# Reordering the start-up loads of an eight-core encoder trunk: norm rows, lambda vectors and tables behind the first weight chunks

## Chip, cores and metric

One Trainium2 chip, eight of its cores. Every core runs the same program on its own slice of the work; nothing is exchanged between them. The time of a run is the device time of the slowest core, in microseconds.

## Reference

A two-layer bidirectional encoder is run on two request batches (256 and 512 tokens of width 1024) with shared weights, all in float32. Cut to what matters here:

```python
def encoder_layer(x, layer_idx, ...):
    h = rms_norm(x, attn_norm, NORM_EPS)
    proj = h @ w_in                                   # 1024 -> 2304
    q_g, k_g, v_g, q_d, k_d, v_d = jnp.split(proj, SPLITS, axis=-1)
    q_g = axial_rope(rms_norm(q_g, gqa_q_norm)); k_g = axial_rope(rms_norm(k_g, gqa_k_norm))
    o_g = gqa_attention(q_g, k_g, v_g)                # 8 query heads, 2 key/value heads
    q_d, k_d = rope(q_d), rope(k_d)
    lam = exp(sum(lq1 * lk1)) - exp(sum(lq2 * lk2)) + lambda_init
    o_d = diff_attention(q_d[..., 0, :], q_d[..., 1, :], k_d[..., 0, :], k_d[..., 1, :], v_d, lam)
    o_d = rms_norm(o_d, diff_sub_norm, DIFF_NORM_EPS) * (1 - lambda_init)
    x = x + concat([o_g, o_d]) @ w_out
    h = rms_norm(x, ffn_norm, NORM_EPS)
    gate, up = split(h @ w_gate_up)
    return x + (silu(gate) * up) @ w_down
```

## The kernel before, in words

Each core holds 512 tokens as four row tiles t = 0..3 of 128 tokens and computes one of them to the end: in layer 0 it works on all four tiles, in layer 1 the queries, the output projection and the feed-forward part are computed for one tile only. Every float32 product is made of three matmuls: both operands are split into a high and a low part, and hi*hi, hi*lo and lo*hi are added up in PSUM (`mm3`, lines 1364 to 1366).

The weights stream through in chunks of 512 KB, in a fixed order (`STREAM`). Chunk n is loaded by SyncE into one of six raw buffers (line 504), its high part is made on ScalarE (`high(n)`, line 651) and its low part on VectorE (`low(n)`, line 933). There are four split buffers while a layer projects, so the split of chunk n waits until TensorE has done with chunk n-4, and the load of chunk n+6 waits for `low(n)`.

Layer 0 projects in five groups: G_KV (key and value of the grouped heads, two chunks of 256 columns, numbers 0 and 1), G_Q (chunks 2 to 5), G_DQ (6 to 9), G_DK (10 to 13) and G_DV (14 to 17). In each group TensorE goes through the chunks, and within a chunk through the four tiles. `ITEMS` lists these (group, chunk) steps, and every engine's program walks the same list by hand-written order: `split_beside` issues the split of the chunk that lies three ahead, so in step (G_KV, 0) ScalarE and VectorE split chunk 3, in step (G_KV, 1) chunk 4, and so on. Only after that, at the last chunk of a group, do they read the group's results out of PSUM (`read_projection`). That order matters: ScalarE copies the G_KV results (line 726) behind `high(3)` and `high(4)`, so it does so only when chunks 3 and 4 have landed. G_Q's tiles 2 and 3 are accumulated in the PSUM banks that G_KV's tiles 0 and 1 occupied, so TensorE waits at (G_Q, 0) for those copies.

The q and k heads are normed with a root mean square whose power is taken on GpSimd (lines 553, 555), scaled on VectorE (line 1048) and rotated on VectorE (`rotate`, lines 1104 to 1118). TensorE transposes the rotated units of a group (line 1408) two chunks into the next one: G_KV's behind the tiles of (G_Q, 2), G_Q's behind the tiles of (G_DQ, 2). ScalarE copies them out (`copy_qkT`, line 697).

The start. SyncE issues the loads of the input rows x0 to x3, the identity and the first weight chunks; between chunk 1 and chunk 2 it loads the lambda vectors (256 KB, one row to all partitions) and a small table, and between chunk 2 and chunk 3 the q and k gains, the gain of the sub-norm and the rotation tables (512 KB). GpSimd loads the norm gains of the next two norms (512 KB each, one row to all partitions) as soon as the four rows are normed (line 548). A row tile is squared and summed on ScalarE (line 668), its inverse root is taken on GpSimd, VectorE multiplies it out (`normed_row`, line 950), TensorE transposes it (line 1391), ScalarE and VectorE write its two parts (lines 687, 979). Behind the fourth row VectorE runs `lambdas` (lines 996 to 1018): product, sum, an Exp on ScalarE (line 847), and eight small instructions on two numbers per partition. Behind the split of chunk 3 it runs `layer_constants` (lines 1024, 1029), which multiplies the rotation tables by the q and k gains.

Of the kernel before, what the change touches and what calls it, by code (L numbers as in the profile page):

```python
# [19 lines left out]
ALU = mybir.AluOpType  # L20
ACT = mybir.ActivationFunctionType
# [6 lines left out]
T = 4  # L28
# [183 lines left out]
def build(nc, x_seq, w_in, w_out, gqa_q_norm, gqa_k_norm, lam_vectors, sub_gains, gains, w_gate_up, w_down,  # L212
          ident_c, rope_c, laminit_c, y):
    ctx = ExitStack()
    with ctx:
# [123 lines left out]
        ms_half_done = Signal("ms_half_done")  # L339
        h_half_ready = Signal("h_half_ready")  # L340
        h_ready = Signal("h_ready")
        h_tr = Signal("h_tr")
# [142 lines left out]
        def _(sp):  # L485
# [21 lines left out]
            def load_lambdas():  # L507
                sp.dma_start(lam_in[:, :, :, :].rearrange("p i l d -> p (i l d)"),
                             row(lam_vectors.rearrange("i l d -> (i l d)"))).then_inc(lam_loaded.sem, 16)
                sp.dma_start(laminit[:, :, :], laminit_c).then_inc(laminit_loaded.sem, 16)  # L510

            def load_constants():
                for i, src in enumerate((gqa_q_norm, gqa_k_norm)):
                    sp.dma_start(qk_gain[:, i, :, :].rearrange("p l d -> p (l d)"),
                                 row(src.rearrange("l d -> (l d)"))).then_inc(const_loaded.sem, 16)
                sp.dma_start(sub_all[:, :], sub_gains).then_inc(const_loaded.sem, 16)
                sp.dma_start(rope[:, :, :, :], rope_c).then_inc(const_loaded.sem, 16)
# [6 lines left out]
            load_x(3)  # L524
            load_weights(1)
            load_lambdas()
            load_weights(2)
            load_constants()
            for n in range(3, CHUNKS):
                load_weights(n)  # L530
            e = norm_event(L, 0, 0)
            for c, ready in enumerate((h_half_ready.at(0, 1), h_ready.at(0, e))):
# [8 lines left out]
        def _(pool):  # L541
# [56 lines left out]
            for l in range(L):  # L598
                nq = NQ[l]
                for t in range(T):  # L600
                    row_rms(l, 0, t)
                if l == 0:
                    load_gain(1)

                pool.wait_ge(h_ready.sem, h_ready.at(0, norm_event(l, 0, T - 1)))
                load_gain(2 * l + 2)
                for (g, t), n in NORMED[l].items():
                    heads = PROJ[g][3]
                    b = n % 2
                    if n >= 2:  # L610
                        pool.wait_ge(scaled.sem, scaled.at(l, n - 2))
                    inverse_rms(l, n, hss[:, b, 0:heads], hss_done, hms[:, b, 0:heads], hms_done,
                                hrstd[:, b, 0:heads], hrstd_done, eps_col[:, 0:heads])
                if l == 0:
                    split_pair(l, 0)
                    split_pair(l, 1)
# [21 lines left out]
        def _(act):  # L638
# [193 lines left out]
            for l in range(L):  # L832
                nq = NQ[l]
                if l == 0:
                    row_squares(0, 0, 0)
                    row_squares(0, 0, 1)
                    transposed_high(0, 0, 0)
                    high(0)
                    row_squares(0, 0, 2)
                    transposed_high(0, 0, 1)  # L840
                    row_squares(0, 0, 3)
                    for t in range(2, T):
                        transposed_high(0, 0, t)
                        high(t - 1)

                    act.wait_ge(lam_step.sem, 2)
                    act.activation(lam_exp[:, :, :], lam_sum[:, :, :], ACT.Exp).then_inc(lam_exp_done.sem, 1)

                for g, c, _, before, behind in ITEMS[l]:
                    split_beside("in", l, g, c)  # L850
                    for u in before + behind:
                        copy_qkT(l, *u)
                    if c == KT // PROJ[g][2] - 1:

# [73 lines left out]
        def _(dve):  # L928
# [11 lines left out]
            def normed_row(l, m, t):  # L940
# [6 lines left out]
                else:  # L947
                    dve.wait_ge(first_gain_spread.sem, 2)
                row_gain = gain[:, i % 2, :] if i else bank[:, 4:6, :].rearrange("p b c -> p (b c)")
                dve.scalar_tensor_tensor(h_row[:, e % T, :], x[:, t, :], rstd[:, e % T:e % T + 1], row_gain,  # L950
                                         ALU.mult, ALU.mult).then_inc(h_ready.sem, 1)
# [39 lines left out]
            def lambdas():  # L991

                dve.wait_ge(lam_loaded.sem, 16)
                dve.wait_ge(laminit_loaded.sem, 16)
                pairs = lam_in[:, :, :, :].rearrange("p (s a) l d -> p s a (l d)", a=2)
# [18 lines left out]
                dve.wait_ge(lam_step.sem, 7)  # L1014
                dve.wait_ge(const_loaded.sem, 16 * 4)
                dve.tensor_scalar(map_scale[:, :], lam_s[:, 1, :], MAP_SCALE, None, ALU.mult)
# [3 lines left out]
            def layer_constants(l):  # L1020

                for i in range(2):
                    g = qk_gain[:, i, l, :]
# [216 lines left out]
            for l in range(L):  # L1240
                nq = NQ[l]
                if l == 0:
# [7 lines left out]
                    for t in range(2, T):  # L1250
                        transposed_low(0, 0, t)
                        low(t - 1)
                    lambdas()

                for g, c, rotated, before, behind in ITEMS[l]:
                    split_beside("in", l, g, c)
                    for u in before if l else []:
                        heads_low(l, *u)
                    for u in rotated:
                        rotate(l, *u)  # L1260
                    for u in behind if l else []:
                        heads_low(l, *u)
                    if g == G_KV and c == 0:
                        layer_constants(l)
# [96 lines left out]
        def _(pe):  # L1361
# [18 lines left out]
            def transpose_rows(l, m, t, halves=range(2)):  # L1380
                e = norm_event(l, m, t)
                for b in halves:
                    if len(halves) == 1 and b == 0:
                        pe.wait_ge(h_half_ready.sem, h_half_ready.at(0, 0))
# [506 lines left out]
```

## Time and profile before

| | us |
|---|---|
| time, median of 3 runs (lowest to highest) | 868.16 (867.73 to 869.52) |
| time of the profiled execution | 871.49 |
| span of its slowest core, core 5 | 869.6 |
| spans of its eight cores | 859.8 to 869.6 |
| TensorE busy on core 5 | 832.6 |
| VectorE, ScalarE, GpSimd busy on core 5 | 524.8, 405.7, 90.6 |

The profile is that of one execution, on its slowest core. A time is the longest core's; a span runs from a core's first instruction to its last, and 1.89 us lie outside it. "Busy" counts the time in which an engine executes; the time that it waits is listed with what released it. The granted clock is the share of TensorE's full clock (2.4 GHz) that it was given. Line numbers are those of the kernel before.

### The profile page before, as it was taken

How to read it: one execution, taken by the hardware profiler on the slowest of the kernel's cores; microseconds unless marked ns; L12 is line 12 of the kernel's file. 1: busy time of each engine (PE TensorE's matmuls, PEld its weight loads, DVE VectorE, ACT ScalarE, POOL GpSimd, SP SyncE). 2: the span in 40 equal slices, each digit the busy share in tenths (PEclk: the TensorE clock that was granted, in tenths of full speed). 3: DMA queues.
4: the chain of work that ended last, by engine and by line, in shares of the span. 5: the costliest groups of instructions: out<-in, count | busy, mean ns of one | idle time of the engine just before them, and what ended most of it. 6: DMA issues, size and time to landing. Idle time of an engine off the chain costs nothing.

```text
span 869.6 us, 12584 instructions; the slowest of 8 cores (859.8 to 869.6 us)
## 1 busy us (share of the span) xinstructions
PE 832.6 (96%) x5046; PEld 685.6 (79%) x5046; DVE 524.8 (60%) x752; ACT 405.7 (47%) x714; POOL 90.6 (10%) x154
## 2 busy tenths in 40 slices
PE   7699999998999999999999999999999999799996
PEld 5587887876788988888888888888889786678885
DVE  5456559999835644343343343334268699799995
ACT  6253337888823522212212212212136438688883
POOL 2124001218421000000000000000011000300000
PEclk9799999999999999999999999999999999899999
DMA  8833230000022543333333333323114614699990
GB/s 200 253 101 88 83 96 26 3 2 2 2 81 90 131 136 98 97 89 105 98 89 104 97 90 105 96 92 103 49 48 143 206 64 147 219 302 322 322 332 27
DMA packets 85580, 102.99 MB, mean 118 GB/s; under 512 B 3473, under 2 KB 53009, under 8 KB 85522
## 3 DMA queue, kind: packets, MB, share of 16 engines
q1 hardware_dynamic: 84944, 100.09, 37.5%
q0 software_dynamic: 576, 2.10, 0.8%
q8 instruction: 40, 0.66, 0.3%
q14 instruction: 18, 0.15, 0.1%
q10 hardware_dynamic: 2, 0.00, 0.0%
HBM read 101.65 MB, written 0.52 MB: 117 GB/s over the span
## 4 chain that ended last, share of the span: by engine, by line
PE 79%; DVE 12%; DMA 3%; ACT 2%; issue 2%; SPq 2%; POOL 1%; DVEq 0%; POOLq 0%; ACTq 0%
PE bank L1364 15%; PE bank L1366 14%; PE bank L1365 14%; PE bank L1613 9%; PE bank L1614 9%; PE bank L1615 9%; PE bank L1469 3%; DVE neg_max L1123 3%; DMA w_raw<-in_w_in 3%; DVE probT L1144 2%; PE bank L1461 2%; DVE w_lo L933 1%; DVE stage L1139 1%; PE bank L1456 1%; PE bank L1408 1%
## 5 line engine op out<-in xcount | busy, mean ns | idle before, releaser
L651 ACT ACTIVATE w_hi<-w_raw 128x1024 fp32r<-128x1024 f32 x161 | 169.0, 1060 | 312.9 <-PE bank L1366 149.9
L933 DVE TENSOR_TENSOR w_lo<-w_raw,w_hi 128x1024 fp32r<-128x1024 f32 x161 | 194.6, 1224 | 159.7 <-ACT w_hi L651 157.7
L1364 PE MATMUL bank<-w_hi,hT 128*128 128x512 f32 (+1 forms) x448 | 173.2, 387 | 8.5 <-ACT stage L726 7.2
L1366 PE MATMUL bank<-w_hi,hT 128*128 128x512 f32 (+1 forms) x448 | 168.7, 377 | 0.0
L1365 PE MATMUL bank<-w_lo,hT 128*128 128x512 f32 (+1 forms) x448 | 168.4, 376 | 0.0
L1613 PE MATMUL bank<-hT,w_hi 128*128 128x512 f32 (+1 forms) x368 | 140.0, 381 | 0.1
L1614 PE MATMUL bank<-hT,w_hi 128*128 128x512 f32 (+1 forms) x368 | 139.8, 380 | 0.0
L1615 PE MATMUL bank<-hT,w_lo 128*128 128x512 f32 (+1 forms) x368 | 139.8, 380 | 0.0
L1364 PEld LDWEIGHTS bank<-w_hi,hT 128*128 128x128 f32 x448 | 86.3, 193 | 24.2 <-ACT stage L726 7.6
L1366 PEld LDWEIGHTS bank<-w_hi,hT 128*128 128x128 f32 x448 | 86.1, 192 | 15.4
L1365 PEld LDWEIGHTS bank<-w_lo,hT 128*128 128x128 f32 x448 | 86.4, 193 | 13.6
L1364 PE MATMUL bank<-w_hi,actT_hi 128*128 128x512 f32 x220 | 85.9, 391 | 0.2 <-DVE actT_lo L1225 0.2
L1366 PE MATMUL bank<-w_hi,actT_lo 128*128 128x512 f32 x220 | 85.6, 389 | 0.0
L1365 PE MATMUL bank<-w_lo,actT_hi 128*128 128x512 f32 x220 | 85.6, 389 | 0.0
L1613 PEld LDWEIGHTS bank<-hT,w_hi 128*128 128x128 f32 x368 | 69.2, 188 | 13.5 <-DVE hT L979 0.4
L1615 PEld LDWEIGHTS bank<-hT,w_lo 128*128 128x128 f32 x368 | 69.2, 188 | 13.1
L1614 PEld LDWEIGHTS bank<-hT,w_hi 128*128 128x128 f32 x368 | 69.2, 188 | 13.0
L1469 PEld LDWEIGHTS bank<-v,probT 128*128 128x128 f16 x1200 | 50.1, 98 | 15.6 <-issue 7.3
L1469 PE MATMUL bank<-v,probT 128*128 128x64 bf16 (+1 forms) x1200 | 55.6, 202 | 4.9 <-DVE probT L1144 4.1
L1238 DVE TENSOR_TENSOR x<-x,bank 128x512 f32<-128x512 f32 x48 | 32.8, 686 | 44.7 <-PE bank L1366 44.7
L747 ACT ACTIVATE stage<-bank,neg_max 128x512 f32<-128x512 f32 x80 | 54.4, 690 | 8.9 <-DVE neg_max L1123 8.8
L1123 DVE TENSOR_REDUCE neg_max<-bank 128x2 f32<-128x1024 f32 x40 | 48.4, 1215 | 0.9 <-PE bank L1456 0.9
(119 smaller groups left out, 933.7 us busy)
## 6 DMA issues: line engine op xcount, KB each, us to landing
w_raw<-in_w_gate_up SPq DMA_DIRECT2D x75, 512.0 KB, 5.0
w_raw<-in_w_down SPq DMA_DIRECT2D x37, 512.0 KB, 4.8
w_raw<-in_w_in SPq DMA_DIRECT2D x36, 512.0 KB, 4.3
w_raw<-in_w_out SPq DMA_DIRECT2D x13, 512.0 KB, 4.1
stage<-in_w_gate_up SPq DMA_DIRECT2D x7, 512.0 KB, 6.5
x<-in_w_gate_up SPq DMA_DIRECT2D x6, 512.0 KB, 9.9
x<-in_w_down SPq DMA_DIRECT2D x6, 512.0 KB, 9.1
x<-in_x_seq SPq DMA_DIRECT2D x4, 512.0 KB, 7.5
```

Source lines behind the costliest of these rows:

```text
L651: act.activation(w_hi[SPLIT_SLOT[n]][:, :], w_raw[RAW_SLOT[n]], ACT.Copy).then_inc(w_hi_done.sem, 1)
L747: act.activation(prob[:, b, h, :], bank[:, 2 * b + h, :], ACT.Exp, bias=neg_max[:, b, h:h + 1], accum_out=row_sum[:, e % ROWS, h:h + 1]).t ...
L933: dve.tensor_tensor(w_lo[s][:, :], w_raw[RAW_SLOT[n]], w_hi[s][:, :].bitcast(F32), ALU.subtract).then_inc(w_lo_done.sem, 1)
L1123: dve.tensor_reduce(neg_max[:, b, :], bank[:, 2 * b:2 * b + 2, :], AX.X, ALU.max, negate=True).then_inc(max_done.sem, 1)
L1238: dve.tensor_tensor(xs, xs, bank[:, down_bank(g, c, t), :], ALU.add).then_inc(down_added.sem, 1)
L1364: pe.matmul(out, a_hi, b_hi, start=first, stop=False)
L1365: pe.matmul(out, a_hi, b_lo, start=False, stop=False)
L1366: return pe.matmul(out, a_lo, b_hi, start=False, stop=last)
L1469: last = pe.matmul(out, probT[:, b, a, k, :], v[i][:, k, vcol:vcol + width], start=(k, a, i) == terms[0], stop=(k, a, i) == terms[-1])
L1613: pe.matmul(o, hi[:, k, :], a_hi, start=k == 0, stop=False)
L1614: pe.matmul(o, hi[:, k, :], a_lo, start=False, stop=False)
L1615: last = pe.matmul(o, lo[:, k, :], a_hi, start=False, stop=k == KT - 1)
```

## The change

Five edits, all in the first part of layer 0:

- SyncE's order of loads: chunks 2 and 3 follow chunk 1 directly, then come the q and k gains and the rotation tables, then chunks 4, 5 and 6, and behind chunk 6 the lambda vectors, their table and the gain of the sub-norm.
- GpSimd loads the gains of the next two norms behind the head norms of G_KV and G_Q instead of behind the four row norms; its wait for the fourth normed row goes in layer 0.
- `lambdas` moves on VectorE from behind the fourth row into step (G_Q, 2), behind the split of chunk 7; the Exp moves on ScalarE into the same step, behind the split of chunk 7 and behind the copies of G_KV's four transposed units. It waits for two small loads instead of one, and no longer for the tables.
- `layer_constants` moves in layer 0 from step (G_KV, 0) into step (G_Q, 0), behind the split of chunk 5, and waits there for the tables.
- The first row is multiplied out in two halves, with a signal each, and TensorE transposes the first half on the first signal.

```diff
@@ sync: load_lambdas, load_constants, order of loads
                 sp.dma_start(laminit[:, :, :], laminit_c).then_inc(laminit_loaded.sem, 16)
+                sp.dma_start(sub_all[:, :], sub_gains).then_inc(laminit_loaded.sem, 16)
...
-                sp.dma_start(sub_all[:, :], sub_gains).then_inc(const_loaded.sem, 16)
                 sp.dma_start(rope[:, :, :, :], rope_c).then_inc(const_loaded.sem, 16)
...
-            load_weights(1)
-            load_lambdas()
-            load_weights(2)
+            for n in range(1, 4):
+                load_weights(n)
             load_constants()
-            for n in range(3, CHUNKS):
+            for n in range(4, CHUNKS):
                 load_weights(n)
+                if n == RAW:
+                    load_lambdas()
@@ gpsimd
-                if l == 0:
-                    load_gain(1)
-
-                pool.wait_ge(h_ready.sem, h_ready.at(0, norm_event(l, 0, T - 1)))
-                load_gain(2 * l + 2)
+                if l:
+                    pool.wait_ge(h_ready.sem, h_ready.at(0, norm_event(l, 0, T - 1)))
+                    load_gain(2 * l + 2)
                 for (g, t), n in NORMED[l].items():
...
                 if l == 0:
+                    load_gain(1)
+                    load_gain(2)
                     split_pair(l, 0)
@@ scalar
-                    act.wait_ge(lam_step.sem, 2)
-                    act.activation(lam_exp[:, :, :], lam_sum[:, :, :], ACT.Exp).then_inc(lam_exp_done.sem, 1)
                 for g, c, _, before, behind in ITEMS[l]:
                     split_beside("in", l, g, c)
                     for u in before + behind:
                         copy_qkT(l, *u)
+                    if l == 0 and (g, c) == (G_Q, 2):
+                        act.wait_ge(lam_step.sem, 2)
+                        act.activation(lam_exp[:, :, :], lam_sum[:, :, :], ACT.Exp).then_inc(lam_exp_done.sem, 1)
@@ vector: normed_row
+                if e == 0:
+                    for c in range(2):
+                        cols = slice(c * COLS, (c + 1) * COLS)
+                        dve.scalar_tensor_tensor(h_row[:, 0, cols], x[:, 0, cols], rstd[:, 0:1], row_gain[:, cols],
+                                                 ALU.mult, ALU.mult).then_inc(
+                                                     (h_ready if c else first_half_ready).sem, 1)
+                    return
@@ vector: lambdas, layer_constants, order
-                dve.wait_ge(laminit_loaded.sem, 16)
+                dve.wait_ge(laminit_loaded.sem, 16 * 2)
...
-                dve.wait_ge(const_loaded.sem, 16 * 4)
...
             def layer_constants(l):
+                dve.wait_ge(const_loaded.sem, 16 * 3)
...
-                    lambdas()
                 for g, c, rotated, before, behind in ITEMS[l]:
                     split_beside("in", l, g, c)
...
+                    if l == 0 and (g, c) == (G_Q, 0):
+                        layer_constants(l)
+                    if l == 0 and (g, c) == (G_Q, 2):
+                        lambdas()
                     for u in rotated:
                         rotate(l, *u)
...
-                    if g == G_KV and c == 0:
+                    if l and g == G_KV and c == 0:
                         layer_constants(l)
@@ tensor: transpose_rows
-                    if len(halves) == 1 and b == 0:
+                    if e == 0 and b == 0:
+                        pe.wait_ge(first_half_ready.sem, 1)
+                    elif len(halves) == 1 and b == 0:
                         pe.wait_ge(h_half_ready.sem, h_half_ready.at(0, 0))
```

## Rows read from the trace of the kernel before

**Rows 1.** The page's first part, core 5: busy us, share of span, instructions.
```profile
PE 832.6 (96%) x5046; PEld 685.6 (79%) x5046; DVE 524.8 (60%) x752; ACT 405.7 (47%) x714; POOL 90.6 (10%) x154
```

**Rows 2.** Spans and mean granted clock by core.
```profile
core 0: 861.6 us, clock 0.996
core 1: 864.2 us, clock 0.994
...
core 3: 862.3 us, clock 0.996
...
core 5: 869.6 us, clock 0.989
core 6: 866.0 us, clock 0.994
core 7: 865.5 us, clock 0.992
```

**Rows 3.** Timeline, core 5, TensorE: start, duration, instruction [idle before, releaser].
```profile
21.90 0.39 PE L1364 MATMUL bank<-w_hi,hT 128*128 128x256 f32 x1 [0.36 <-DVE hT L979]
...
39.29 0.79 PE L1364 MATMUL bank<-w_hi,hT 128*128 128x512 f32 x1 [7.18 <-ACT stage L726]
```

**Rows 4.** Timeline, core 5, ScalarE: the split of chunk 4.
```profile
37.58 1.06 ACT L651 ACTIVATE w_hi<-w_raw 128x1024 fp32r<-128x1024 f32 x1 [2.62 <-DMA w_raw<-in_w_in]
```

**Rows 5.** Stretches, core 5: length, busy by engine, granted clock, DMA share, GB/s.
```profile
0.00:14.00 14.00, 7.95 (x23) 4.89 (x24) 4.89 (x5) 7.63 (x12) 3.08 (x13) 1.00 0.84 230
14.00:26.00 12.00, 11.64 (x85) 11.41 (x85) 10.14 (x17) 5.76 (x10) 2.02 (x5) 1.00 0.82 133
14.00:38.00 24.00, 17.75 (x123) 16.69 (x122) 13.15 (x27) 7.24 (x12) 2.02 (x5) 0.93 0.86 214
16.00:18.00 2.00, 2.00 (x14) 1.98 (x13) 1.88 (x3) 0.75 (x2) 0.99 (x2) 1.00 0.41 85
32.00:34.00 2.00, 0.11 (x1) 0.00 (x0) 0.00 (x0) 0.10 (x1) 0.00 (x0) 1.00 0.96 337
36.00:44.00 8.00, 4.71 (x11) 3.74 (x12) 5.99 (x22) 5.00 (x18) 3.44 (x8) 0.50 0.74 259
```

**Rows 6.** Line 1408, TensorE, cores 3, 5, 6, 7: first and last start.
```profile
L1408 PE MATMUL bank<-ident,stage x88: 270/272/329, 42.3 to 709.4; 128*128 128x128 f32 x88
...
L1408 PE MATMUL bank<-ident,stage x88: 270/272/329, 51.5 to 718.8; 128*128 128x128 f32 x88
...
L1408 PE MATMUL bank<-ident,stage x88: 270/272/328, 47.0 to 714.1; 128*128 128x128 f32 x88
...
L1408 PE MATMUL bank<-ident,stage x88: 270/272/328, 46.0 to 713.1; 128*128 128x128 f32 x88
```

**Rows 7.** Timelines, TensorE, cores 3, 6, 7, 1, 4, in this order.
```profile
22.70 0.39 PE L1364 MATMUL bank<-w_hi,hT 128*128 128x256 f32 x1 [0.36 <-DVE hT L979]
...
23.30 0.39 PE L1364 MATMUL bank<-w_hi,hT 128*128 128x256 f32 x1 [0.43 <-DVE hT L979]
...
22.60 0.39 PE L1364 MATMUL bank<-w_hi,hT 128*128 128x256 f32 x1 [0.36 <-DVE hT L979]
...
34.92 0.79 PE L1364 MATMUL bank<-w_hi,hT 128*128 128x512 f32 x1 [2.31 <-ACT stage L726]
...
33.60 0.50 PE L1364 MATMUL bank<-w_hi,hT 128*128 128x512 f32 x1 [1.77 <-ACT stage L726]
```

**Rows 8.** Timeline, core 5, VectorE: second row, lambda chain, split of chunk 8.
```profile
9.73 1.28 DVE L950 SCALAR_TENSOR_TENSOR stage<-x,rstd,bank 128x1024 f32<-128x1024 f32 x1 [1.73 <-POOL rstd L555]
...
22.92 0.42 DVE L996 TENSOR_TENSOR qkT<-qkT 128x256 f32<-128x256 f32 x1
...
24.85 0.17 DVE L1013 RECIPROCAL lam_s<-lam_s 128x2 f32<-128x2 f32 x1
...
58.23 1.23 DVE L933 TENSOR_TENSOR w_lo<-w_raw,w_hi 128x1024 fp32r<-128x1024 f32 x1 [5.50 <-ACT w_hi L651]
```

**Rows 9.** Timeline, core 5, TensorE: transposes of the third rotated unit of G_Q.
```profile
78.30 0.66 PE L1408 MATMUL bank<-ident,stage 128*128 128x128 f32 x4 [0.20 <-DVE stage L1118]
```

More of the change, by code:

```diff
@@ L340, in build @@
         h_half_ready = Signal("h_half_ready")
+        first_half_ready = Signal("first_half_ready")
         h_ready = Signal("h_ready")
```

## Prediction, made before the changed kernel was run

> **What bounds the kernel now.** I read the table of busy times first: TensorE is busy for 832.6 of core 5's 869.6 us [rows 1], so only its waits and its slow-clock stretches can be won. Second, the spans of all cores, because the slowest core is the time: core 5 ends at 869.6, the next, core 6, at 866.0, and core 3 at 862.3 [rows 2], although all run one program. Third, TensorE's timeline on core 5 and the one long wait in it: before 39.29 it stands 7.18 us, released by ScalarE's copy of the first G_KV unit [rows 3]. ScalarE could not copy because in its order the split of chunk 4 comes first, and that one had itself waited for the chunk's load until 37.58 [rows 4]. From there to TensorE's restart it takes 39.29 - 37.58 = 1.71 us. Fourth, the stretches: while it stood the granted clock fell, to 0.50 over 36 to 44 us, which is the 1.2 GHz level [rows 5].
>
> Fifth, what this costs on each core, counted between two points of TensorE's program that all cores pass: the last wait for a transposed row (point 1) and the first transposes of rotated units (point 2, the first start of line 1408). Core 3 takes 42.3 - 22.70 = 19.6 us, core 5 51.5 - 21.90 = 29.6, core 6 47.0 - 23.30 = 23.7, core 7 46.0 - 22.60 = 23.4 [rows 3, 6, 7]. Core 3 is the one almost without the wait, so core 5 loses 10.0 us there (7.18 of standing, 2.8 of slow clock), core 6 4.1, core 7 3.8. From point 2 to the last use of the same line all four need the same, 667.1 to 667.3 us [rows 6]: nothing of the loss is made up later, and nothing else separates the cores until there.
>
> **The change part by part.** *Loads ahead of chunk 4.* The wait ends with the landing of chunk 4, and it hurts only if ScalarE starts that split later than 39.29 - 7.18 - 1.71 = 30.4 us. In the new order the bytes to move up to and with chunk 4 are four rows (2.10 MB), the identity (0.07), five chunks (2.62), the two q and k gains (0.13) and the tables (0.52): 5.44 MB. By 14 us core 5 has moved 230 x 14 = 3.22 MB [rows 5], and up to there the order is unchanged, so 2.22 MB are left. What leaves the queue ahead of it: 0.26 MB of lambda vectors, two tiny tables, and on GpSimd's queue 1.05 MB of norm gains. The trace doesn't show at which rate the new mix would run, so I bound it. At the fastest stretch (32 to 34 us, 337 GB/s) chunk 4 is there at 20.6; at the rate of the slow stretch 14 to 26 us (133 GB/s) at 30.7; at the mean of 14 to 38 us (214 GB/s) at 24.4 [rows 5]. I take the mean, since it holds both weight loads and one-row-to-all loads, as the new mix does. All three lie at or under 30.4, so core 5's wait goes, the slow end leaving 0.3 us, less than the 1.77 us after which core 4 still ran its next matmul at 0.50 us, where 2.31 us on core 1 led to 0.79 [rows 7]. What is next late is nothing on the loads: the split of chunk 4 must then wait for TensorE to leave chunk 0, just behind point 1, which is earlier than 24.4.
>
> *What that gives by core.* Spans less the loss: core 5 869.6 - 10.0 = 859.6, core 6 866.0 - 4.1 = 861.9, core 7 865.5 - 3.8 = 861.7. Core 1 has at least its 2.31 us wait to lose, 864.2 - 2.3 = 861.9; cores 0, 2 and 4 end at 861.6 or earlier as it is [rows 2, 7]. Core 3 has nothing to lose: it becomes the slowest, with 862.3.
>
> *Lambda chain.* Its first two instructions (0.42 us for the product [rows 8], the sum alike) fall, in step (G_Q, 2), into VectorE's wait for the split of chunk 8, 5.50 us long on core 5 [rows 8]. The rest starts where ScalarE would have started that split: the chain from the product to the reciprocal lasted 25.02 - 22.92 = 2.1 us, less 0.9 for the first two leaves 1.2 for the Exp and five small instructions, and three more of that size add 0.3. So VectorE is free 1.5 us after the point from which the split needed 1.06 and a handover, 1.1 in all: the low part of chunk 8 comes 0.4 us later. Behind it in VectorE's order stand the head norms of G_Q, then GpSimd's powers, then the rotations, and TensorE already waits 0.20 us for the third rotated unit [rows 9]. There is no slack, so I charge 0.4 us on every core, with 0 (if the late Exp finds a gap) and 2.4 (the whole chain uncovered) as its ends. The wait for the lambda loads themselves costs nothing: another 1.31 MB (chunks 5 and 6, lambda vectors) behind chunk 4 land by 30.6 at 214 GB/s and by 40.6 at 133; VectorE needs them just ahead of point 2, at about 42.
>
> *Edits with one answer.* `layer_constants` (two passes over the tables) comes before the rotations of G_KV instead of before its head norms; its cover is that VectorE reads G_KV some microseconds earlier, and the rotated units are needed only at point 2. The norm gains are issued behind the powers for G_Q; GpSimd then has nothing to do until the rotated G_Q units are there, and they are first used behind the whole attention, while six raw buffers let chunks land several steps ahead. Without that cover it would be their share of the transfers, 1.05 MB at 214 GB/s = 4.9 us. SyncE's next wait, for `low(1)`, hides the issue of the three moved small loads.
>
> *First row in halves.* The first half can be transposed about 0.6 us earlier, half of the 1.28 us pass. But VectorE's low part of row 0 stands behind the pass over row 1, which starts at 9.73 when GpSimd delivers it [rows 8]; TensorE's next work needs that low part. I take 0, with -0.6 and +0.1 (one more instruction) as ends.
>
> *Sum.* 862.3 + 0.4 = 862.7 us of span for core 3, against 869.6. With the 871.49 - 869.6 = 1.89 us outside the span: **864.6 us**. The profiled 871.49 lies above all three timed runs (867.73 to 869.52). Core 6 with 866.0 + 1.89 = 867.9 is close to the median 868.16, so I read core 5's long wait as that execution's bad luck and leave 864.6 unscaled; the expected gain against the median is 3.6 us, 0.4%. If instead the whole execution was 3.3 us slow, it is 861.3.
>
> **The rivals.** *B, only bytes count.* The slow stretch belongs to the weights too, and chunk 4 comes earlier only by the 1.31 MB taken out ahead of it at the fastest rate: 1.31 / 0.337 = 3.9 us, so 33.7 on core 5, a wait of 3.3 us and, as on core 6, some 1.8 us of slow clock (4.1 less its wait of about 2.3, like core 1's). Core 5 then ends at 859.6 + 5.1 + 0.4 = 865.1 at least, and with the 0.6 us by which a slower handover could stretch it, 865.7: 867.0 to 867.6. For it: the high rates at 32 us. Against it: the 85 GB/s at 16 to 18 us, just when the lambda vectors and the tiny table pass [rows 5]. The Trainium skill's page "DMA: Bandwidth & Descriptors", section "Specifications", puts a core's share of HBM at about 358 GB/s; by that figure (an estimate) the taken-out bytes are worth 3.7 us, nearly the same as B, and the 85 to 133 GB/s rows show transfers far below that limit.
>
> *C, slower.* The place is again chunk 4: with the small loads gone, eight cores read the same weight chunks in step and all run at the rate of the worst stretch, 85 GB/s [rows 5]. Then 2.22 MB take 26.1 us, chunk 4 lands at 40.1, core 5 waits 9.7 us and loses 2.8 to the clock: 859.6 + 12.5 + 0.4 + 1.89 = 874.4. It decides from a rate of 2.22 / 23.6 = 94 GB/s down. Against it: 337 GB/s was reached with weights and gains in flight.
>
> *D, the new waits cost clock.* The whole lambda chain (2.4 us) ends up ahead of G_Q's transposes, TensorE waits that long on every core, and the clock falls as behind core 6's wait (1.8): 862.3 + 4.2 + 1.89 = 868.4. The rows speak against it: 1.77 us of waiting on core 4 cost no visible clock [rows 7]. "TensorE: Matmul & The Clock Gate" in the Trainium skill (Part 1) tells of a kernel in which frequent short idling between groups of matmuls made the clock swing between its two levels; by that rule D would come about, and the rows of core 4 do not agree with it.
>
> *E, it does nothing.* The other cores' traffic, not this core's order, sets when chunk 4 lands: 868.16 + 0.4 = 868.6.
>
> **How the numbers follow.** A (forecast) 0.68, B 0.17, C 0.05, D 0.05, E 0.05. A measurement of this kernel tells 0.2% (1.7 us) from no change, so faster means under 866.4: A, 0.68. B, D and E are within it: 0.27. C is slower: 0.05. The range goes from A with the slow-execution reading, 861.3, to B's upper end, 867.6: A and B hold 0.85.
>
> **What would show it.** In the changed kernel's profile: the 7.18 us wait before (G_Q, 0)'s third tile is gone on all cores, and point 1 to point 2 takes 19.6 us everywhere (A right); ScalarE starts the split of chunk 4 near 24 us (33 would be B, 40 C). TensorE's wait for the third rotated unit of G_Q is about 0.6 us instead of 0.20, clock 1.00 (2.4 and a lower clock would be D). The eight spans lie within 4 us, core 3's kind of end (862 to 863) the latest. Wrong would be: a new wait at the lambda loads, or cores whose ends stay spread over 10 us.

## The result and the profile after

The changed kernel took 864.84 us (median of six), against 868.06 us for the kernel before in the same set; the ratio is 0.995, its 95% interval 0.9935 to 0.9966. The forecast was 864.6 us. In two of the six executions the cores of one die ran at a lower clock (930.42 and 946.93 us), in two of the seven of the last kernel below two cores did (874.88 and 875.12), and three of the four sets of experiments come from chips on which the clock granted over the span was 0.91 to 0.97 for every kernel, so that times are compared only within a set and these three sets serve mainly for the start, where rows show the clock at 1.00 up to 26 us. Measured once more on a chip without that (the last experiment), the ratio was 0.9937, interval 0.9923 to 0.9952.

The other four executions took 863.58, 863.72, 863.78 and 865.90 us; their median, from which the ratio comes, is 863.75. The 864.84 lies halfway between 863.78 and 865.90, and no execution took it. The execution of 865.90 is the profiled one; its slowest core is core 4 with 864.0 us, which leaves 1.9 us outside the span. Spans by core, as in [rows 2], and the busy line of TensorE on the slowest core:

```profile
core 0: 861.3 us, clock 0.995
core 1: 861.5 us, clock 0.996
core 2: 860.4 us, clock 0.996
core 3: 862.2 us, clock 0.994
core 4: 864.0 us, clock 0.992
core 5: 859.1 us, clock 0.996
core 6: 863.9 us, clock 0.992
core 7: 861.2 us, clock 0.994
```
```profile
PE 831.6 (96%) x5046; PEld 686.0 (79%) x5046; DVE 525.2 (61%) x753; ACT 404.9 (47%) x714; POOL 90.8 (11%) x154
```

Core 5, 869.6 us before, is now the fastest. On the core with the long wait, the timelines of TensorE (point 1) and of ScalarE (the splits of chunks 2 and 3 together, then of chunk 4) now read:

```profile
21.62 0.39 PE L1376 MATMUL bank<-w_hi,hT 128*128 128x256 f32 x1 [0.38 <-DVE hT L989]
```
```profile
20.37 2.01 ACT L654 ACTIVATE w_hi<-w_raw 128x1024 fp32r<-128x1024 f32 x2
25.20 1.06 ACT L654 ACTIVATE w_hi<-w_raw 128x1024 fp32r<-128x1024 f32 x1 [2.83 <-DMA w_raw<-in_w_in]
```

The split of chunk 4 starts at 25.20 instead of 37.58 us [rows 4], and TensorE has no wait behind it: the one of 7.18 us [rows 3] has no counterpart. The stretches of [rows 5] on core 5, with the columns as there, and two of core 4:

```profile
0.00:14.00 14.00, 7.90 (x22) 4.85 (x23) 5.02 (x6) 7.45 (x12) 2.54 (x13) 1.00 0.85 234
14.00:26.00 12.00, 11.62 (x88) 11.29 (x87) 9.56 (x11) 7.24 (x11) 0.88 (x3) 1.00 0.88 258
14.00:38.00 24.00, 23.62 (x152) 21.72 (x151) 19.68 (x44) 13.19 (x29) 4.50 (x11) 1.00 0.83 252
18.00:20.00 2.00, 2.00 (x19) 1.96 (x18) 1.90 (x3) 1.72 (x4) 0.00 (x0) 1.00 0.59 126
36.00:44.00 8.00, 8.00 (x39) 6.58 (x38) 6.09 (x16) 1.83 (x3) 0.00 (x0) 1.00 0.52 162
```
```profile
18.00:20.00 2.00, 2.00 (x19) 2.00 (x18) 1.62 (x4) 1.87 (x3) 0.00 (x0) 1.00 0.51 108
728.00:732.00 4.00, 4.00 (x52) 3.19 (x51) 3.48 (x7) 3.19 (x10) 0.00 (x0) 0.59 0.13 48
```

From 14 to 26 us core 5 now moves 258 GB/s where it moved 133 (it was the worst: the other seven moved 184 to 256, and all eight move 243 to 258 now), in 14 to 38 us TensorE is busy 23.62 of 24 us instead of 17.75, and the clock stays at 1.00. A slow stretch is left (126 GB/s in 18 to 20 us), but TensorE does not wait for it. The whole chip, cut at the prediction's points and completed by the stretch from the last rotated transposes to the end of the span (us; worked out from the timelines, the starts of line 1408, now 1422, and the spans, core by core):

| core | 0 | 1 | 2 | 3 | 4 | 5 | 6 | 7 | mean |
|---|---|---|---|---|---|---|---|---|---|
| split of chunk 4 starts, before | 32.6 | 33.2 | 30.8 | 29.8 | 31.9 | 37.6 | 34.0 | 33.0 | 32.8 |
| after | 25.3 | 25.3 | 24.7 | 24.5 | 25.2 | 25.2 | 25.4 | 24.7 | 25.0 |
| point 1, before | 22.8 | 22.4 | 22.3 | 22.7 | 21.6 | 21.9 | 23.3 | 22.6 | 22.5 |
| after | 21.3 | 22.1 | 21.3 | 21.7 | 22.4 | 21.6 | 21.9 | 21.9 | 21.8 |
| point 1 to 2, before | 21.1 | 23.7 | 19.9 | 19.6 | 21.7 | 29.6 | 23.7 | 23.4 | 22.8 |
| after | 19.6 | 19.6 | 19.6 | 19.6 | 19.6 | 19.6 | 19.6 | 19.6 | 19.6 |
| last rotated transposes to end, before | 150.4 | 150.9 | 150.4 | 152.9 | 150.3 | 150.8 | 151.9 | 152.4 | 151.3 |
| after | 152.9 | 152.3 | 152.1 | 153.5 | 154.6 | 150.5 | 154.9 | 152.2 | 152.9 |

Between point 2 and the last rotated transposes lie 667.1 to 667.3 us before and 667.4 to 667.5 after. So 3.2 us per core are won between points 1 and 2 (10.0 on core 5), 0.25 are lost in the middle, and in this execution 1.6 are lost at the end, most of all on cores 4 and 6. Where on core 4 they are lost shows TensorE's timeline in layer 1's attention:

```profile
723.91 0.37 PE L1483 MATMUL bank<-v,probT 128*128 128x64 bf16 x7
726.37 0.55 PE L1483 MATMUL bank<-v,probT 128*128 128x64 bf16 x13 [2.09 <-issue]
```

Inside a row of 20 products, which no semaphore separates, TensorE stands 2.09 us, and then the granted clock is 0.59 over 728 to 732 us (the stretch above). Six of the eight cores stand there after the change, 1.47 to 2.15 us, and three did before (cores 1, 3 and 6, 0.52 to 1.47). The three that stand over 2 us (3, 4, 6) are just those whose clock then falls in 724 to 732; the three with 1.47 to 1.81 keep it. SyncE's timeline on core 4 shows what is in flight, six loads of 512 KB issued in one go:

```profile
714.56 0.88 SPq L505 DMA_DIRECT2D w_raw<-in_w_out  x2
715.49 3.06 SPq L505 DMA_DIRECT2D w_raw<-in_w_gate_up  x4
```

### The profile page after: what moved, and what is told of

Same layout as the page of the kernel before. It is cut to its first block, busy times and chain, and to the rows that moved or that the text cites. A ratio compares the mean times of both kernels' runs of the same rounds, so it can differ in the third digit from the quotient of the medians.

```text
span 864.0 us, 12584 instructions; the slowest of 8 cores (859.1 to 864.0 us)
## 1 busy us (share of the span) xinstructions
PE 831.6 (96%) x5046; PEld 686.0 (79%) x5046; DVE 525.2 (61%) x753; ACT 404.9 (47%) x714; POOL 90.8 (11%) x154
## 4 chain that ended last, share of the span: by engine, by line
PE 82%; DVE 12%; ACT 2%; issue 2%; POOL 1%; DMA 1%; DVEq 0%; SPq 0%; POOLq 0%; ACTq 0%
PE bank L1376 15%; PE bank L1378 15%; PE bank L1377 15%; PE bank L1627 9%; PE bank L1629 9%; PE bank L1628 9%; PE bank L1483 3%; DVE neg_max L1133 2%; PE bank L1475 2%; DVE w_lo L936 2%; PE bank L1470 2%; DVE probT L1154 2%; DVE stage L1149 1%; PE bank L1405 1%; PE bank L1422 1%
## 5 line engine op out<-in xcount | busy, mean ns | idle before, releaser
L1627 PEld LDWEIGHTS bank<-hT,w_hi 128*128 128x128 f32 x368 | 69.2, 188 | 13.3 <-DVE hT L989 0.3
L1248 DVE TENSOR_TENSOR x<-x,bank 128x512 f32<-128x512 f32 x48 | 32.8, 686 | 44.7 <-PE bank L1378 44.7
```

The lines of the kernel that those rows point to most:

```text
L1248: dve.tensor_tensor(xs, xs, bank[:, down_bank(g, c, t), :], ALU.add).then_inc(down_added.sem, 1)
L1627: pe.matmul(o, hi[:, k, :], a_hi, start=k == 0, stop=False)
```

## The experiments

My theory: chunk 4 was late because loads that all partitions of all cores read from one row, and tiny ones, are slow out of proportion to their bytes, and the change takes them out of its way. The rival is B of the prediction, that only bytes count. A second question is which part of the move does it, and a third whether the standing in the products is what eats the rest. In the first set the kernel before took 895.53 us.

**Norm gains late, nothing else** (on the kernel before; GpSimd's two gain loads behind the powers for G_Q).
```diff
-                if l == 0:
-                    load_gain(1)
-                pool.wait_ge(h_ready.sem, ...)
-                load_gain(2 * l + 2)
+                if l:
+                    pool.wait_ge(h_ready.sem, ...)
+                    load_gain(2 * l + 2)
...
                 if l == 0:
+                    load_gain(1)
+                    load_gain(2)
```


> Only the two norm-gain loads (1.05 MB) move behind the head norms; everything else is the kernel before. If what counts is bytes ahead of chunk 4 (rival), 1.05 of the 1.31 MB are gone, worth 3.1 to 4.9 us (337 to 214 GB/s): ScalarE starts the split of chunk 4 near 28 to 30 us on most cores, the wait before (G_Q, 0) is gone or under 1 us, the time is within 1 us of the changed kernel, 863.6 to 865. If the slow stretch comes from the lambda vectors and the tiny loads among the weights (mine), they are still there: the split starts at 29 to 33 us, a wait of up to 2 us with some clock loss stays on the worst core, and the time lies about halfway, 865 to 867.

Measured: 893.71 us. The split of chunk 4 starts at 27.3 to 31.5 us, mean 29.0, which is 3.8 earlier than in the kernel before; 14 to 26 us run at 182 to 213 GB/s. No core has the wait at (G_Q, 0). Moving 1.05 MB out for 3.8 us is 276 GB/s: this part by itself behaves as B says, and the expectation that a wait of up to 2 us would stay on the worst core missed.

**Order of SyncE only** (the changed kernel with the gains early again and the first row in one piece).
```diff
+                if l == 0:
+                    load_gain(1)
+                pool.wait_ge(h_ready.sem, ...)
+                load_gain(2 * l + 2)
...
-                if e == 0:
-                    for c in range(2):
...
```


> The new order on SyncE with the lambda chain and the constants moved; norm gains early as before, first row in one piece. By bytes (rival) only 0.26 MB are gone: the split of chunk 4 starts 0.8 to 1.2 us earlier than before, about 32 us, the wait stays at 1 to 2 us or more on several cores, time 866.5 to 868. If the small one-row loads were the slow ones (mine), it starts at 27 to 30 us, the wait is nearly gone, time 864 to 865.5.

Measured: 893.2 us; the split at 24.7 to 27.8, mean 26.0, 6.9 us earlier than before, at 230 to 260 GB/s, and again no wait on any core. What leaves chunk 4's way here is 0.26 MB of lambda vectors and two tables of 1 and 2 KB; at 337 GB/s [rows 5] that is 0.8 us. Bytes don't explain 6.9. Each of the two parts alone removes the wait, and they overlap: both together give 7.8 us.

One row of this run narrows my theory. The norm gains are loads of one row to all partitions too, and here they were early again. On core 6 in 24 to 28 us, all queues, then GpSimd's queue, which carries nothing but the gains:

```profile
DMA packets 470, 1.30 MB, mean 324 GB/s; under 512 B 32, under 2 KB 32, under 8 KB 469
q0 software_dynamic: 206, 0.77, 56.8%
```

On all eight cores 0.50 to 0.77 MB of gains pass in these 4 us, beside weights, at 253 to 365 GB/s in all. So being one row for all partitions does not make a load slow by itself. The gains differ from the lambda vectors in the length of the row (4 KB against 2), in the queue and in the place; no run varies these one by one.

**Changed kernel with the first row in one piece.**
```diff
-                if e == 0:
-                    for c in range(2):
...
-                    if e == 0 and b == 0:
-                        pe.wait_ge(first_half_ready.sem, 1)
-                    elif len(halves) == 1 and b == 0:
+                    if len(halves) == 1 and b == 0:
```


> The changed kernel with the first row multiplied out in one piece again. If the halves give nothing (mine), the same as the changed kernel, 863.5 to 864.8, and the last wait for a transposed row comes at the same 21.3 to 22.4 us. If they are what brought it forward by about half a microsecond (rival), 0.5 us longer.

Measured: 893.92 us, the split at 24.1 to 26.6. TensorE's first transposes start at 8.5 us (mean of the cores) instead of 8.0, but point 1 comes at 22.04 (20.9 to 23.0), against 21.80 in the changed kernel's first profile, 21.98 and 21.93 in two others. The half-row gives 0.1 to 0.2 us at the most, inside the spread of executions. So the halves do not explain that point 1 came 0.65 us earlier in the changed kernel's first profile than in the one profile of the kernel before; the two runs above have it at 21.97 and 22.11.

**More one-row bytes, more bytes, more tiny loads.** Three kernels put four further loads between chunks 1 and 2 of the changed kernel, into a buffer that is not in use yet. In the first, each load is the 256 KB of the lambda vectors, one row read by all 128 partitions; in the second, the same bytes from 128 different rows; in the third, 2 KB each. The kernel before took 927.45 us in this set, in a single execution.
```diff
-            for n in range(1, 4):
+            load_weights(1)
+            for i in range(4):                    # with one of these three lines:
+                sp.dma_start(qkT[:, 2 + i, :], row(lam_vectors...))          # one row
+                sp.dma_start(qkT[:, 2 + i, :], x_seq[rows(i), 0:TOK])        # 128 rows
+                sp.dma_start(qkT[:, 2 + i, 0:2 * L]..., laminit_c)           # tiny
+            for n in range(2, 4):
                 load_weights(n)
...
-                dve.wait_ge(laminit_loaded.sem, 16 * 2)
+                dve.wait_ge(laminit_loaded.sem, 16 * 6)
```


> The changed kernel with four more loads of 256 KB between chunks 1 and 2, each one row of 2 KB read for all 128 partitions, into a part of a tile that is not in use yet. In the changed kernel the split of chunk 4 starts at 24.5 to 25.4 us. If rows read by all partitions of all cores are slow (mine), the 1.05 MB cost 7 to 11 us (the stretches with the lambda vectors ran at 85 to 133 GB/s): 32 to 36 us, and the wait before (G_Q, 0) comes back with 2 to 6 us. If only bytes count (rival), 1.05 MB at 255 GB/s are 4.1 us: 29 to 30, hardly a wait.

> The same four loads of 256 KB at the same place, but of 128 different rows each. By both theories 4.1 us: the split of chunk 4 starts at 29 to 30 us. What the one-row kernel has beyond that is the price of reading one row.

> Instead four more loads of 2 KB at the same place, 16 bytes for each partition. By bytes they cost nothing (rival): the split of chunk 4 starts at 24.5 to 25.4 us as in the changed kernel. If tiny pieces hold the queue (mine, from the 85 GB/s at 0.41 DMA share with 153 of 235 packets under 512 bytes), each costs about 0.6 us or more: 27 to 28 us.

Measured: 931.71, 922.29 and 921.62 us. Core 6 in 14 to 26 us, its split of chunk 4 and, where there is one, TensorE's wait at (G_Q, 0), in the kernel with the one-row loads and then in the one with different rows:

```profile
14.00:26.00 12.00, 11.63 (x86) 11.36 (x86) 7.29 (x9) 4.75 (x8) 1.23 (x3) 1.00 0.79 80
```
```profile
38.48 1.06 ACT L657 ACTIVATE w_hi<-w_raw 128x1024 fp32r<-128x1024 f32 x1 [4.07 <-DMA w_raw<-in_w_in]
```
```profile
40.19 0.79 PE L1379 MATMUL bank<-w_hi,hT 128*128 128x512 f32 x1 [4.78 <-ACT stage L732]
```
```profile
14.00:26.00 12.00, 11.72 (x88) 11.28 (x86) 9.70 (x11) 6.85 (x11) 1.29 (x3) 1.00 0.86 251
```
```profile
29.82 1.06 ACT L657 ACTIVATE w_hi<-w_raw 128x1024 fp32r<-128x1024 f32 x1 [5.90 <-DMA w_raw<-in_w_in]
```

The same 1.05 MB cost 12.2 us as one-row loads (mean start of the split 37.2 against 25.0, so 86 GB/s) and 4.7 us as distinct rows (29.7; 225 GB/s). With the one-row loads six cores run at 78 to 102 GB/s (cores 4 and 5 at 213 and 167) and the wait at (G_Q, 0) is back on all eight, 1.1 to 4.8 us; with distinct rows all eight run at 247 to 260 and none waits. Point 1 to point 2 takes 29.1 us in the mean with the one-row loads and 21.5 with distinct rows. What passes so slowly is mainly the added loads themselves: they are issued between 4 and 9 us and land 10.6 to 21.8 us later, against 10.0 to 12.6 with distinct rows, and the weights queue behind them. That decides against B, on the same bytes in the same place, for this row of 2 KB on SyncE's queue. The Trainium skill's page "DMA: Bandwidth & Descriptors", section "Latency and other measured facts", tells of copies whose 128 rows lie 4 or 8 MiB apart and that run at 103 GB/s, half of the 207 at a distance of 512 KiB, and puts it, as an inference, to streams in step on the same memory channels. The 78 to 102 GB/s here are alike in size, which shows no more than that: the runs do not show which part of the path is the narrow one, nor whether the eight cores read one copy of the row.

The tiny loads delay the split on four of eight cores only (28.3 to 31.5 us on 0, 3, 4 and 6; 24.2 to 25.7 on the others). SyncE's timelines tell them apart. The burst that begins with chunk 4, on core 6 (delayed) and on core 1 (not):

```profile
15.98 9.36 SPq L505 DMA_DIRECT2D w_raw<-in_w_in  x3
```
```profile
12.44 2.90 SPq L505 DMA_DIRECT2D w_raw<-in_w_in  x3
```

On the four delayed cores it is issued at 13.8 to 16.1 us, on the four others at 12.2 to 12.8, in the changed kernel at 10.3 to 11.8. From there to the split it is 12 to 15.5 us in either case. The issue of a load is thus on the path of chunk 4, and it costs about as much for 2 KB as for 512 KB: 0.7 to 0.9 us for each of the four tiny loads, 1.1 to 1.6 for each of the two chunks behind them. But the four take 2.9 to 3.7 us on all eight cores alike. What sets the delayed cores apart is the issue of the gains and tables that come next, 3.6 to 4.9 us against 1.9 to 2.4; why it is longer there, the runs do not show. In the kernel before, the burst that holds chunk 4 in second place began at 11.3 to 13.3 us. My prediction counted bytes from 14 us on and no issue time at all.

**Layer 1's extra weights paced** (the changed kernel; the load of each extra buffer waits for scores of layer 1's attention, so that the six loads above are not issued in one go).
```diff
+                    sp.wait_ge(scores_done.sem, scores_done.at(1, 2 + EXTRA_HT.index(s)))
```


> The changed kernel, in which six weight loads that layer 1 issues at once (about 715 us) wait for one attention step each. In the changed kernel six of eight cores stand 1.5 to 2.1 us inside a row of products without a semaphore wait (about 724 us), with the loads at full rate. If that is TensorE's program arriving late behind the burst (mine), the standing is gone on all cores, their time from the last line-1422 transposes to the end falls to 150 to 151 us from 150.5 to 154.9, and the time is 861 to 863. If it belongs to the program's place alone (rival), the standing stays and the time is that of the changed kernel, or longer by what the later loads cost.

Measured: 892.23 us in the first set, where the other three kernels took 893.2 to 893.92. No core stands in the products, while three to four of eight do in each of the other three (0.2 to 1.8 us). Twice more, beside the changed kernel itself, and with a shorter tail of the lambda chain and G_Q's rotations ahead of two splits:

> The changed kernel as it stands, on the same chip as the next two. Expected: 3.5 to 4.5 us under the kernel before, about 863.7 on a chip like the first; TensorE stands 1.5 to 2.1 us inside a row of products in layer 1 on more than half of the cores.

> The changed kernel with layer 1's six early weight loads spread over six attention steps. If the standing inside the products is the program arriving late behind the burst of loads (mine): no standing on any core, and the time 1 to 2.5 us under the changed kernel on the same chip. If it only moves to another place (rival): the same time within 0.5 us.

```diff
-                    if l == 0 and (g, c) == (G_Q, 2):
+                    if l == 0 and (g, c) == (G_DQ, 1):
                         act.wait_ge(lam_step.sem, 2)
...
+                    if l == 0 and (g, c) == (G_DQ, 3):
+                        lambda_scales()
...
+                    if late_split:
+                        split_beside("in", l, g, c)
```


> The paced kernel, in which the second half of the lambda chain moves from step (G_Q, 2) to (G_DQ, 3), the Exp to (G_DQ, 1), and the rotations of G_Q come ahead of the splits of chunks 9 and 10. If those waits are VectorE's chain alone (mine), TensorE's wait for the third rotated unit of G_Q (0.44 us) and for the fourth (0.15) is gone and the time is 0.5 to 0.6 us under the paced one. If ScalarE or GpSimd holds the chain (rival), a wait of 0.2 us or more stays there.

Measured: 900.65 (changed), 900.88 (paced) and 900.28 us (paced, shorter tail), the kernel before 902.59. Seven of eight cores of the changed kernel stand in the products (0.46 to 2.43 us), none in the two paced ones. The part behind the last rotated transposes takes 162.2 us in the mean without pacing, 160.9 with it and 161.5 with the shorter tail as well; in the first set it was 160.6 with pacing and 160.4 to 161.1 without. So the rows show no gain beyond their spread, and in time nothing arrives. On this chip the clock was low from 43 to 710 us as well, and from point 2 to the last rotated transposes the cores took 676 to 692 us instead of 667, with either kernel.

**The same pair on a chip without that low clock.** Here the kernel before took 869.68 us.

> The changed kernel once more, beside the next one. Mine: 3.2 us under the kernel before where the granted clock is 1.00 behind the start, as in its first timing; where the clock is lower throughout, 2 us. Split of chunk 4 on ScalarE at 24 to 26 us on all cores, TensorE standing inside a row of products of layer 1 on half of the cores or more, 0.5 to 2.5 us each.

> The changed kernel with layer 1's extra weight loads held until the scores before them are done, the tail of the lambda chain one projection step earlier and G_Q's rotations ahead of two splits. If the standing inside the products costs the end: no core stands there, the part behind the last rotated transposes is about 1 us shorter, and the third rotated unit's wait (0.24 us more than in the kernel before) is gone; 0.5 to 1.5 us under the changed kernel. Rival, that the granted clock alone sets the end: the standing is gone and the time is the same within 0.5 us.

Measured: the changed kernel 863.85 us (863.48 to 866.13), ratio to the kernel before 0.9937 (0.9923 to 0.9952); paced with the shorter tail 862.72, 0.9916 (0.9901 to 0.9930). Five of its seven executions took 862.07 to 862.78, all below the fastest of the changed kernel. The medians, with these five, differ by 863.85 - 862.50 = 1.35 us. But the reason is not the one I gave. On core 4, the changed kernel and the other one at the same place:

```profile
723.99 0.37 PE L1483 MATMUL bank<-v,probT 128*128 128x64 bf16 x7
725.83 0.55 PE L1483 MATMUL bank<-v,probT 128*128 128x64 bf16 x13 [1.47 <-issue]
```
```profile
723.76 0.75 PE L1493 MATMUL bank<-v,probT 128*128 128x64 bf16 x20
```

The standing is gone on all eight cores (five had it, 0.38 to 1.47 us), and yet from the last rotated transposes to the end cores 0 to 5, which kept a clock of 0.993 to 0.999, need 151.1 to 152.4 us, mean 151.5, against 151.7 on the same cores of the changed kernel. The gain lies in the middle: from point 2 to the last rotated transposes 666.4 to 666.5 us instead of 667.4 to 667.5. On core 3, the first, third and fourth transposes of G_Q's rotated units, in the changed kernel and in the other one:

```profile
63.77 0.60 PE L1422 MATMUL bank<-ident,stage 128*128 128x128 f32 x4
...
68.03 0.66 PE L1422 MATMUL bank<-ident,stage 128*128 128x128 f32 x4 [0.44 <-DVE stage L1128]
...
70.22 0.66 PE L1422 MATMUL bank<-ident,stage 128*128 128x128 f32 x4 [0.15 <-DVE stage L1128]
```
```profile
63.85 0.60 PE L1432 MATMUL bank<-ident,stage 128*128 128x128 f32 x4
...
67.50 0.60 PE L1432 MATMUL bank<-ident,stage 128*128 128x128 f32 x4
...
69.34 0.60 PE L1432 MATMUL bank<-ident,stage 128*128 128x128 f32 x4
```

From the first to the fourth it is 70.22 - 63.77 = 6.45 us against 69.34 - 63.85 = 5.49, on each of cores 0 to 5 some 0.95 less: nearly all of the 1.0. The two waits list 0.59 of it. The rest goes with them: a product lasts 0.39 to 0.40 us, but where nothing waits the next one starts 0.23 us after the start of the one before, and a listed wait counts only from the end, so each costs about 0.2 more than it lists. The gain thus belongs to the shorter tail and the earlier rotations. The pacing wins something too, and gives it back at the very end. From the last rotated transposes to the transposes of the outputs every core without standing takes 24.3 us, in either kernel, and a core with it 24.3 plus its standing (core 4 of the changed kernel 25.8). To the first wait for the mixed outputs cores 0 to 5 take 37.0 us in the mean without pacing and 36.1 with it. But from the issue of the last two stores to the end of the span it is 3.2 us without pacing and 3.9 with it; why, the runs do not show. So 0.8 us are won and 0.7 lost, and the net of 0.2 is within the spread.

## Why the prediction was right, and where not

**Time and mechanism.** 864.6 forecast; 863.75 is the median of the four executions at full clock and 863.85 that of the second set, so the forecast was 0.8 us too long, and the 0.24 us to the median of six is luck. The mechanism, A, held: the wait is gone on all eight cores, point 1 to point 2 takes 19.6 us on each, and the clock is 1.00 from 20 to 75 us. Core 5 lost its 10.0 us exactly there.

**Landing of chunk 4.** Taken 24.4 (20.6 to 30.7), measured 24.5 to 25.4 at the split. The rate behind it was mis-sized: 214 GB/s assumed, 252 measured in 14 to 38 us, and more bytes were under way than the 2.22 MB counted, since chunks 5 and 6 share the rate. Two errors of opposite sign nearly cancel. The text has all three bounds at or under 30.4; the slow one, 30.7, is above it and leaves the 0.3 us of wait that it names. SyncE's issue time, 0.4 to 3.3 us for a load of 1 or 2 KB in the two kernels, was no term of the sum, and the tiny-load runs show that it is one.

**Lambda chain.** Forecast 0.4 us on TensorE's wait for the third unit of G_Q; measured 0.43 to 0.45 against 0.20 [rows 9], so 0.24. Core 4, TensorE, then ScalarE (the Exp and the split of chunk 8), then VectorE:

```profile
68.97 0.66 PE L1422 MATMUL bank<-ident,stage 128*128 128x128 f32 x4 [0.44 <-DVE stage L1128]
```
```profile
47.48 0.20 ACT L855 ACTIVATE lam_exp<-lam_sum 128x4 f32<-128x4 f32 x1
47.58 1.05 ACT L654 ACTIVATE w_hi<-w_raw 128x1024 fp32r<-128x1024 f32 x1
```
```profile
47.71 0.16 DVE L1011 TENSOR_TENSOR lam_dif<-lam_exp 128x2 f32<-128x2 f32 x1 [3.76 <-ACT lam_exp L855]
...
48.85 0.15 DVE L1027 TENSOR_TENSOR sub_gain<-sub_all,laminit 128x2 f32<-128x2 f32 x1
48.92 1.22 DVE L936 TENSOR_TENSOR w_lo<-w_raw,w_hi 128x1024 fp32r<-128x1024 f32 x1
```

From the Exp to the end of the last small instruction it is 48.85 + 0.15 - 47.48 = 1.52 us, as worked out (1.5), and the low part begins 1.44 us behind the Exp where it would have begun 1.1 behind the split's start: 0.34 late. The step was right; of the delay, 0.24 reached TensorE.

**Halves of the first row.** Taken at 0 from -0.6 to +0.1; the transposes start 0.5 us earlier and point 1 at most 0.2. Right, for the reason given: on core 5 VectorE's low part of row 0 starts behind the pass over row 1, at 10.99 us in the changed kernel and at 10.93 with the row in one piece.

**The end, the step that failed.** "Nothing else separates the cores until there" holds only up to the last rotated transposes. I carried each core's end over from one execution and called core 3 the slowest with 862.7. Measured: core 4 with 864.0 in the profiled execution, and core 3 at 862.2; in the three others the longest span is 861.8 to 861.9, and core 3 ends at 858.3 to 860.8. The part behind those transposes is not a property of a core: on core 4 it was 150.3 us before, 154.6 after, and 152.3 when the changed kernel was run again. So 864.6 lies between its executions (863.6 to 865.9) by luck, for reasons that the sum did not contain: point 1 earlier by 0.65 us in the mean, and the end's spread of some 2 us. Of that spread the rows show two parts. The standing arrives in full at the transposes of the outputs (24.3 us plus the standing). Where the clock falls as well, more is lost: on core 4 2.09 us of standing, 0.7 more to those transposes (the clock falls to 0.59), and 1.5 from there to the mixed outputs, 13.1 us instead of 11.65 (the clock is 0.81 in 735 to 740 us; core 7, at 0.73 there, loses as much without having stood). Together that is the 4.3 us by which its end grew, from 150.3 to 154.6. Three cores stood in the products before the change as well, and three or four in the kernels of the first set; the runs do not show that the change causes it.

**The rivals.** B would have put the split at 33.7 and left 3.3 us of wait; neither came, and equal bytes at 86 and 225 GB/s refute its premise, though the gains alone behaved by it. C is refuted: weights read by all cores came at 243 to 258 GB/s, not 85, and the one-row runs, where the wait returned, do not bear it out, since there the added rows are slow and not the weights. D: no long wait ahead of G_Q (0.43 to 0.45 us) and no clock lost there (1.00). The rule of the Trainium skill's page "TensorE: Matmul & The Clock Gate" (Part 1) on frequent short idling did not come true in this stretch. At 726 us single standings of 2.04 to 2.15 us were followed by a lower clock (0.59 on core 4), those of 1.47 to 1.81 by none. E: the kernel's own order did set the landing.

## What to carry to other kernels

Count start-up loads by kind as well as by bytes, and measure the kind: here a row of 2 KB copied to all partitions on the weights' queue cost 2.6 times as much as the same bytes from distinct rows, while rows of 4 KB on another queue passed at full rate. Loads that the first matmuls do not need, small ones too, belong behind the weights that they do need. When a wait hits cores unequally, measure each core between two points of the program that all pass; what is won there is what the slowest core had lost. Don't carry the end of a core's span over from one execution: cut it apart and look at how each piece spreads first.

## What the runs showed of the hardware that was not expected

A row of 2 KB read for all partitions, on SyncE's queue: 78 to 102 GB/s per core on six cores, with the same bytes from distinct rows at 247 to 260; norm gains of 4 KB a row, on GpSimd's queue, passed beside weights at 253 to 365. Loads of 1 and 2 KB held SyncE 0.4 to 3.3 us each at their issue, and a chunk of 512 KB issued alone 0.4 to 1.4 in the kernel before. TensorE can stand 0.2 to 2.4 us in the middle of a row of matmuls with no semaphore in between, while a burst of weight loads is in flight (core 4 of the first profile moves 337 GB/s in 724 to 728 us), and did so in none of the four profiles with the burst paced. In core 4's transfers of 714 to 728 us there is one packet of 0.02 MB of the instruction queue; that the standing is the fetch of its own program is my reading, not shown. The Trainium skill's page "Runtime: NRT & Kernel Launch", section "Instruction fetch mechanics", describes each engine's program as refilled in blocks of 16 KiB by its own DMA queue and the cost as mostly hidden. The size of the packet agrees with it; the standing of up to 2.43 us, if it is that fetch, is not hidden.
